# A two-block transformer kernel: turn order of attention matmuls, and work moved inside the first mixer

### What does this kernel compute?

```python
# first block, mixer (512 latent tokens, 256 context tokens, width 1024)
mod_l = (silu(c) @ w_mod[i] + b_mod[i])            # 6 x 1024: shift, scale, gate, twice
p_l = modulate(rmsnorm(h_lat, norm1), sh1_l, sc1_l) @ w_in
y_c, s_f, s_b = ssd_bidir(xs_c, b_c, c_c, dtf_c, dtb_c, a_f, a_b, h0, h0)
y_l, _, _ = ssd_bidir(xs_l, b_l, c_l, dtf_l, dtb_l, a_f, a_b, s_f, s_b)
o_ssd_l = ssd_output(y_l, xs_l, z_l, ssd_d, ssd_norm)
o_hy_l = hyena(p_l[..., OFF_HY:], ..., filt_l, hy_filt_bias, hy_norm, rows)
h_lat = h_lat + g1_l * (concatenate([o_ssd_l, o_hy_l], -1) @ w_out)

# even layer, banded attention: 8 query heads, 2 key heads of 64, window 128
s_band = einsum('bnqhgd,bnkhd->bnhgqk', qb, kb) * scale      # masked to |q-k| <= 128
s_ctx = einsum('bnqhgd,bchd->bnhgqc', qb, k_ctx) * scale
p = softmax(concatenate([s_ctx, s_band, sink_col], -1), -1)
o = einsum(p_ctx, v_ctx) + einsum(p_band, vb)

# odd layer: 8 heads, two softmaxes (t = 0, 1) of 64 dims each
s = einsum('bqhtd,bkhtd->bthqk', q, k) * HEAD_DIM ** -0.5
p = softmax(s, -1)
a = p[:, 0] - lam * p[:, 1]
o = einsum('bhqk,bkhe->bqhe', a, v)                          # e = 128
```

### What was edited?

In the input projection the modulation products of columns 24 to 39 leave VectorE's loop (16 passes over 128x1024 weights, which only later stages use) and are done in the output projection instead, with their loads. The decay sums of the state-space part (`ssdE`), their exponentials and the weights `wd4` are computed inside the input projection's loop, no longer after it, and GpSimd's and TensorE's `everyone` waits around ssd1 become waits for single counts. In the first Hyena round two of the four folds go from GpSimd to VectorE. Two half output projections are issued before the last inverse transform instead of after it.

In the attention helper the pieces of an odd unit's two score tiles are issued in turn, after both tiles' banks are free. Their operands lie on partitions 0 to 63 and 64 to 127. In banded attention the units of the two key heads stand next to each other, their value products are issued in turn into the two partition halves of one bank, and that bank is copied out once with 128 rows, where there were two copies with 64 rows. A third buffer for turned weights is added to the even layer.

```diff
+        if j == 6:
+            b0, b1 = B.take("ssdE0"), B.take("ssdE1")
+            pe.wait_ge(V.at("dt"), B.free("ssdE0"), B.free("ssdE1"))
+            for n, mk in enumerate(["le", "ge", "gt", "lt", "ones", "ones"]):
+                o = b0[:, 96 * n:96 * n + 96] if n < 5 else b1[:, 0:96]
+                i = mm(e, o, k.sq[mk], k.a[:, :, 16 * (n % 2):16 * (n % 2) + 16])
+            i.then_inc(*P.up("ssdE"))
...
-        step(24 + j)
+        if j == 9:
+            dv.wait_ge(A.at("ssdE"), V.now())
+            for d in range(2):
+                e.tensor_tensor(k.wd4[:, d], k.dt[:, :, 16 * d:16 * d + 16], k.E5[:, 1, d], ALU.mult).then_inc(*V.up("wd", d))
...
+        if j == 7:
+            ac.wait_ge(P.at("ssdE"))
+            e.activation(k.Eflat[:, 0:480], B.of("ssdE0")[:, 0:480], AF.Exp).then_inc(*A.up())
+            B.over("ssdE0", A.now())
+            e.activation(k.Eflat[:, 480:576], B.of("ssdE1")[:, 0:96], AF.Exp).then_inc(*A.up("ssdE"))
+            B.over("ssdE1", A.now())
...
@@ -605,13 +625,7 @@
 
 def tensor_ssd(k, pe):
     e, P, V, A, G, B, S = pe.e, k.P, k.V, k.A, k.G, k.B, k.sq
-    everyone(k, pe, "inproj")
-    b0, b1 = B.take("ssdE0", 1, SIX), B.take("ssdE1", 1, SIX)
-    pe.wait_ge(B.free("ssdE0"), B.free("ssdE1"))
-    for n, mk in enumerate(["le", "ge", "gt", "lt", "ones", "ones"]):
-        o = b0[:, 96 * n:96 * n + 96] if n < 5 else b1[:, 0:96]
-        i = mm(e, o, S[mk], k.a[:, :, 16 * (n % 2):16 * (n % 2) + 16])
-    i.then_inc(*P.up("ssdE"))
+    pe.wait_ge(V.at("xT", 11))
     for d, order in ORDERS:
         for st, c in enumerate(order):
             xw = k.xws[(5 * d + st) % 2]
...
-        pe.wait_ge(B.free(("CB", c)))
+        pe.wait_ge(A.at("end", "inproj"), B.free(("CB", c)))
         for g in range(4):
             i = mm(e, bank[:, 128 * g:128 * g + 128], k.B3[:, g, cs], k.C3[:, g, cs])
         i.then_inc(*P.up("CB", c))
         for d in range(2):
             bank = B.take(("off", c, d), 2, SIX)
-            pe.wait_ge(B.free(("off", c, d)))
+            pe.wait_ge(V.at("end", "ssd1"), B.free(("off", c, d)))
...
-    ac.wait_ge(P.at("ssdE"))
-    e.activation(k.Eflat[:, 0:480], B.of("ssdE0")[:, 0:480], AF.Exp).then_inc(*A.up())
-    B.over("ssdE0", A.now())
-    e.activation(k.Eflat[:, 480:576], B.of("ssdE1")[:, 0:96], AF.Exp).then_inc(*A.up("ssdE"))
-    B.over("ssdE1", A.now())
     A.name("end", "ssd1")
-    everyone(k, ac, "ssd1")
+    ac.wait_ge(P.at("end", "ssd1"))
...
-    everyone(k, po, "inproj")
     n = 0
     for d, order in ORDERS:
-        po.wait_ge(V.at("wd", d))
+        po.wait_ge(V.at("wd", d), V.at("xT", 7))
         for st, c in enumerate(order):
             xw = k.xws[n % 2]
             xs = k.xl3[:, c, :] if c < 4 else k.xc3[:, c - 4, :]
-            po.wait_ge(P.at("st", *divmod(n - 2, 5)) if n > 1 else None)
+            po.wait_ge(P.at("st", *divmod(n - 2, 5)) if n > 1 else P.at("used", ("win", 23)) if n else P.at("xT", 11))
             e.tensor_tensor(v3(xw, 64), v3(xs, 64), bc(k.wd4[:, d, c], 2, [128, 16, 64]), ALU.mult).then_inc(*G.up("xw", d, st))
             n += 1
     G.name("end", "ssd1")
...
             filters(n + 1)
+        else:
+            out_half(k, pe, 0, 0)
+            out_half(k, pe, 1, 0)
         for j in range(4):
-            bank = B.take(("inv", n, j))
+            bank = B.take(("inv", n, j), 1, EIGHT if n < 3 else (2, 3, 4, 5, 6, 7))
...
@@ -1001,6 +1011,10 @@
                     B.over(("fil", n, 2 * i + u, c), V.now())
             R.over(("dec", n, i), V.now())
             V.name("PQ", n, i)
+            if n == 0:
+                dv.wait_ge(V.now())
+                e.tensor_tensor(k.fO[:, i, :], PQ[1], PQ[3], ALU.add).then_inc(*V.up())
+                e.tensor_tensor(k.fO[:, 2 + i, :], PQ[1], PQ[3], ALU.subtract).then_inc(*V.up("fO", i))
 
     def fold(n):
         hf, od = ORDER_HY[n]
...
             e.tensor_tensor(k.fE[:, i, :], PQ[0], PQ[2], ALU.add).then_inc(*G.up())
-            e.tensor_tensor(k.fE[:, 2 + i, :], PQ[0], PQ[2], ALU.subtract).then_inc(*G.up())
+            e.tensor_tensor(k.fE[:, 2 + i, :], PQ[0], PQ[2], ALU.subtract).then_inc(*G.up("fE", n, i))
+            if n == 0:
+                continue
             e.tensor_tensor(k.fO[:, i, :], PQ[1], PQ[3], ALU.add).then_inc(*G.up())
             e.tensor_tensor(k.fO[:, 2 + i, :], PQ[1], PQ[3], ALU.subtract).then_inc(*G.up("fold", n, i))
 
...
+        B.take(("out", j), 1, (0, 1) if j in (0, 1, 6, 7) else (2, 3, 4, 5))
+        pe.wait_ge(B.free(("out", j)))
+    w, x = R.of(("wout", j, i2)), (k.z3, k.x2)[i2]
+    pe.wait_ge(R.at(("wout", j, i2)))
+    for q in range(8):
+        if i2 and j == 0:
+            pe.wait_ge(V.at("hyn", "x2", q))
+        i = mm(e, B.of(("out", j)), w[:, 128 * q:128 * q + 128], x[:, q, :], i2 == 0 and q == 0, i2 == 1 and q == 7)
+    i.then_inc(*P.up("out", j, i2))
+    R.over(("wout", j, i2), P.now())
 
 
 def tensor_out(k, pe):
-    e, P, V, B, R = pe.e, k.P, k.V, k.B, k.R
-
-    def half(j, i2):
-        if i2 == 0:
...
-            tensor_back(k, pe, "hyn", m, k.KK[0:16, 512 + 128 * m:640 + 128 * m], k.KK[0:16, 0:512], (6, 7))
+    out_half(k, pe, 4, 0)
+    back(0)
+    back(1)
+    out_half(k, pe, 5, 0)
+    for m in range(2, 8):
+        back(m)
     for j in range(6):
-        half(j, 1)
+        out_half(k, pe, j, 1)
     for j in (6, 7):
-        half(j, 0)
-        half(j, 1)
-    P.name("end", "out")
+        out_half(k, pe, j, 0)
+        out_half(k, pe, j, 1)
+    k.P.name("end", "out")
 
 
...
+        R.over(("wmod", j), V.now())
+
     vector_means(k, dv, "hyn", 8, 16, k.KK[:, 0:512])
     e.tensor_copy(v3(k.KK[0:16, 512:1536], 64), bc(k.sq["ident"][0:16, 0:16], 2, [16, 16, 64])).then_inc(*V.up())
+    step(24)
+    step(25)
...
+    for n in range(8):
+        dv.wait_ge(P.at("hyn", "back", n))
+        e.scalar_tensor_tensor(out=k.x2[:, n, :], in0=k.x2[:, n, :], scalar=k.vec["hy_norm"][:, n:n + 1], in1=B.of(("hyn", "back", n)),
+                               op0=ALU.mult, op1=ALU.mult).then_inc(*V.up("hyn", "x2", n))
+        B.over(("hyn", "back", n), V.now())
+    step(26)
+    step(27)
     dv.wait_ge(k.xin[0].at(2))
     for j in range(8):
+        for i in STEPS_OUT[j]:
+            step(i)
         dv.wait_ge(P.at("out", j, 1))
         e.scalar_tensor_tensor(out=k.h[:, j, :], in0=B.of(("out", j)), scalar=k.mod1[:, 16 + j, 0:1], in1=k.h[:, j, :],
...
         pe.wait_ge(ready(i))
-        for w, pieces in enumerate(u.pieces):
-            bank = B.take((key, "s", i, w), 1 if u.n <= 512 else 2, SIX)
+        banks = [B.take((key, "s", i, w), 1 if u.n <= 512 else 2, SIX) for w in range(at.two)]
+        for w in range(at.two):
             pe.wait_ge(B.free((key, "s", i, w)))
-            for q, kk, c, n in pieces:
-                ins = mm(e, bank[:, c:c + n], q, kk)
-            ins.then_inc(*P.up(key, "s", i, w))
+        for j in range(len(u.pieces[0])):
+            for w in range(at.two):
+                q, kk, c, n = u.pieces[w][j]
+                ins = mm(e, banks[w][:, c:c + n], q, kk)
...
     def values(i):
-        u, pt = at.units[i], at.pt(i)
+        u = at.units[i]
+        if u.with_next:
+            return
         name = (key, "o", u.key)
         if name not in B.use:
             B.take(name, 1, (6, 7))
             pe.wait_ge(B.free(name))
-        ob = B.of(name)[u.p0:u.p0 + u.rows, u.col:u.col + 128]
-        pe.wait_ge(A.at(key, "pt", i), V.at(key, "pt", i) if u.n > 512 else None)
-        for c, v in enumerate(u.vals):
-            ins = mm(e, ob, v, pt[:, 128 * c:128 * c + 128], c == 0, c == len(u.vals) - 1)
-        ins.then_inc(*P.up(key, "o", i))
+        both = (i - 1, i) if u.with_prev else (i,)
+        for j in both:
+            pe.wait_ge(A.at(key, "pt", j), V.at(key, "pt", j) if u.n > 512 else None)
+        for c in range(len(u.vals)):
+            for j in both:
+                t = at.units[j]
+                ob = B.of(name)[t.p0:t.p0 + 64 if len(both) > 1 else t.p0 + t.rows, u.col:u.col + 128]
+                ins = mm(e, ob, t.vals[c], at.pt(j)[:, 128 * c:128 * c + 128], c == 0, c == len(u.vals) - 1)
+        ins.then_inc(*P.up())
+        for j in both:
+            P.name(key, "o", j)
 
     for i in range(N + 3):
...
+    f.PT = [m.take("PT", 768) for _ in range(2)] + [f.rope[:, 1024:1792]]
     f.qb, f.kb = [m.take("qb", 768) for _ in range(2)], [m.take("kb", 768) for _ in range(2)]
     f.c96, f.s96, f.c128, f.s128 = (f.rope[:, 512 * i:512 * i + 512] for i in range(4))
...
@@ -2318,11 +2376,11 @@
             units.append(Unit([pieces], 96 ** -0.5, vals if lat else vals[4:],
                               (o, p0, 64, 128 * (qt % 4), 512 if lat else 256, (h, lat), qt in (3, 5))))
     for i in range(4):
-        for kv in range(2):
...
-            ps = slice(p0, p0 + 64)
-            sk = k.row["sink"][:, i + 4 * kv:i + 4 * kv + 1]
-            for qt in range(6):
+        for qt in range(6):
+            for kv in range(2):
```

(128 more changed lines are left out.)

### Where does the old version spend its time?

How to read it: one execution, slowest core, us unless ns; L and a number is a source line. 1 busy time by engine, 2 the same in 40 slices (tenths; PEclk the granted TensorE clock), 3 DMA queues, 4 the chain that set the end, 5 groups by cost and what they waited for, 6 DMA issues and landing times.

```text
span 4891.1 us, 51544 instructions
## 1 busy us (share of the span) xinstructions
PE 4485.7 (92%) x20694; PEld 3480.8 (71%) x20694; DVE 2607.1 (53%) x4637; ACT 1507.8 (31%) x2531; POOL 1739.5 (36%) x958
## 2 busy tenths in 40 slices
PE   7878988987789999999999899997999979998998
PEld 3767745466568888888888776665888857765886
DVE  4775745159867766655444425654434350484334
ACT  3212211034752322322223234443222231343222
POOL 2244333025954444445444321002222216103442
PEclk9988999998899999999999999988999989998999
DMA  6310200221355545455443200001222112102331
GB/s 220 104 60 14 109 30 18 77 75 52 138 211 181 172 164 176 157 170 176 161 141 107 91 31 20 9 10 43 65 61 69 57 35 61 35 1 61 99 95 48
DMA packets 170618, 440.79 MB, mean 90 GB/s; under 512 B 12203, under 2 KB 78955, under 8 KB 167436
## 3 DMA queue, kind: packets, MB, share of 16 engines
q1 hardware_dynamic: 168060, 422.61, 26.0%
q0 software_dynamic: 2320, 14.88, 0.8%
HBM read 401.79 MB, written 35.65 MB: 89 GB/s over the span
## 4 chain that ended last, share of the span: by engine, by line
PE 67%; DVE 11%; POOL 3%; ACT 2%; issue 1%; DMA 0%; DVEq 0%; ACTq 0%; POOLq 0%
PE psum L254 18%; PE psum L255 18%; PE psum L256 18%; PE psum L260 11%; POOL o L1554 2%; DVE st L2163 2%; PE psum L281 1%; DVE o L1447 1%; DVE Pd L2189 1%; DVE X L1836 0%; ACT P L2234 0%; DVE ffl L1776 0%; DVE o L1449 0%; DVE Pe L2187 0%; DVE rstd L1816 0%
## 5 line engine op out<-in xcount | busy, mean ns | idle before, releaser
L244 POOL TENSOR_TENSOR pair<-raw_ring,pair 128x1024 fp32r<-128x1024 f32 x502 | 1242.7, 2489 | 2052.5 <-ACT pair L236 2052.4
L236 ACT CAST pair<-raw_ring 128x1024 fp32r<-128x1024 f32 x502 | 509.9, 1045 | 372.3 <-PE psum L256 318.9
L254 PE MATMUL psum<-pfh,pair 128*128 128x512 f32 x1152 | 451.6, 392 | 27.3 <-POOL pair L244 25.2
L1629 DVE SCALAR_TENSOR_TENSOR h<-psum,mods,h 128x512 f32<-128x512 f32 x512 | 370.6, 747 | 162.6 <-PE psum L256 160.7
L255 PE MATMUL psum<-pfl,pair 128*128 128x512 f32 x1152 | 449.7, 390 | 0.0
L256 PE MATMUL psum<-pfh,pair 128*128 128x512 f32 x1152 | 449.4, 390 | 0.0
L254 PE MATMUL psum<-ffh,pair 128*128 128x512 f32 (+1 forms) x1056 | 378.0, 358 | 46.5 <-DVE ffl L1776 46.5
L254 PE MATMUL psum<-Ah,pair 128*128 128x512 f32 x1024 | 399.7, 390 | 10.4 <-DVE h L1629 4.9
L255 PE MATMUL psum<-Al,pair 128*128 128x512 f32 x1024 | 399.6, 390 | 0.0
L256 PE MATMUL psum<-Ah,pair 128*128 128x512 f32 x1024 | 399.5, 390 | 0.0
L255 PE MATMUL psum<-ffl,pair 128*128 128x512 f32 (+1 forms) x1056 | 378.1, 358 | 0.0
(11 more groups left out here) (542 smaller groups left out, 9124.7 us busy)
## 6 DMA issues: line engine op xcount, KB each, us to landing
raw_ring<-wmod SPq DMA_DIRECT2D x144, 512.0 KB, 5.3
raw_ring<-peeru SPq DMA_DIRECT2D x128, 512.0 KB, 4.2
raw_ring<-peerv SPq DMA_DIRECT2D x128, 512.0 KB, 4.2
gates<-stage SPq DMA_DIRECT2D x16, 2048.0 KB, 6.3
Gb<-gates SPq DMA_DIRECT2D x32, 1024.0 KB, 9.3
raw_ring<-win SPq DMA_DIRECT2D x48, 512.0 KB, 4.3
raw_ring<-wgate SPq DMA_DIRECT2D x44, 512.0 KB, 3.6
raw_ring<-wup SPq DMA_DIRECT2D x44, 512.0 KB, 3.6
```

What stands on the lines that cost most here:

```text
L236: ac.e.copy(self.pair(t)[0], k.R.of(t)).then_inc(*k.A.up("hi", t))
L244: po.e.tensor_tensor(lo, k.R.of(t), hi.bitcast(F), ALU.subtract).then_inc(*k.G.up("lo", t))
L254: e.matmul(out, w[0], x[0], start=first, stop=False, skip_group_check=True)
L1629: e.scalar_tensor_tensor(out=h[:, j, :], in0=B.of(("down", gi, j)), scalar=m[:, 40 + j, 0:1], in1=h[:, j, :], op0=ALU.mult, op1=ALU.add).t ...
```

### What were the times without the change?

| what | value |
|---|---|
| median of 3 runs | 4901.4 us (4896.05 to 4908.92) |
| profiled execution, its own time | 4892.95 us |
| its span | 4891.1 us |
| TensorE (PE) busy | 4485.7 us, 92% |
| VectorE (DVE) busy | 2607.1 us, 53% |
| ScalarE (ACT) busy | 1507.8 us, 31% |
| GpSimd (POOL) busy | 1739.5 us, 36% |
| chain that ended last | PE 67%, DVE 11%, POOL 3%, ACT 2% |
| 4250 to 4350 us, odd attention | PE 100.0 us, DVE 92.09 us busy |
| 3150 to 3250 us, banded attention | PE 90.40 us, DVE 64.36 us busy |

### What happened to the run time?

The edit hardly moved the run time (-0.3%).

In runs on the same chips the changed kernel takes 4882.27 us (median of 11, 4874.61 to 4887.31) and the kernel before 4896.98 us (median of 11). The ratio is 0.997, with a 95% interval of 0.9959 to 0.998: faster by 14.7 us, where 48 us were forecast.

The account below looks back on a forecast made before the run. It took VectorE to pace the input projection and fill odd attention (92 of 100 us), and banded attention as a cross-engine chain. Mixer 39 us and banded 12 gained, odd 3 lost: 4901.4 - 39 - 12 + 3 = 4853 us, range 4828 to 4882.

Parts of the forecast that it names:

- The modulation products: First mixer's input projection: VectorE sets the pace, so taking out 16 products of 1.22 us saves 14 us (up to 19.5).
- The decay sums moved into the loop: After the input projection's loop: with them done early, the first state copy follows the loop's end near 300, 11 us less.
- Hyena: First mixer: two folds on VectorE cut an 11.1 us wait by 5; half projections fill a 10.4 us gap, net 9.
- Banded attention: Even layer: eight copies fewer, about 1.1 us VectorE wait each, plus the subtraction and overlapping value products, give 12 us.
- Odd attention: Odd layer: scores wait for the second exponential; with full overlap a unit stays near 4.9 to 5.0 us, 3 us lost.

### Why was the prediction wrong?

It forecast 4853 us (48 us less) with a range of 4828 to 4882. The kernel gained 14.7 us (4896.98 to 4882.27 us), the right way, but a third of the forecast, and just above the range. The main cause is in the first mixer's input projection: 25 us were expected there up to the first state copy, and 0.3 us came (159.8 us before, 159.5 after). Two things of about equal weight did it: the modulation products taken out of the loop were worth at most 3.5 us and not 14, and TensorE got a new wait of 10.09 us. From the loop's first silu to its last it was 147.1 us before and 158.7 after: the turn with the new wait grew by 10.7 us, another turn by 3.0, and the rest shrank by 2.1. From the last silu to the state copy 11.9 us were won.

**The modulation products, forecast 14 us: the step was wrong.** It held that VectorE sets the pace of the convolution loop, so 16 products of 1.22 us each would come off it. TensorE's wait for the silu was real, but it didn't show that VectorE was full. The loop is a ring: convolution on VectorE, silu on ScalarE, cast of the next weights, raw copy, next convolution. VectorE idles in it while ScalarE works, and the product lay in that hole: in a turn with it VectorE still waited 0.69 us for the raw copy, in one without it 1.75 us. With the 16 products put back alone, a turn stayed at 10.2 us. In the loop they cost 1.3 us (2.6 us without the turn of the long wait, which varied by 1.3), to the state copy 3.5 us. So 10.5 us of this term never existed.

**The decay sums moved into the loop, forecast 11 us: right in itself, and paid for in a place the forecast didn't look at.** It held that the state copy could follow the loop's end near 300 us, and took for granted that the loop would still end there. The copy does follow the last silu by 0.8 us instead of 12.7, but that silu starts at 307.5 us instead of 299.6. And the move created a new wait. The sums occupy a bank of the ring that the projections use, and ScalarE reads it only after the silu of a convolution still under way. TensorE needed the bank for the next projection and stood 10.09 us; that turn took 20.9 us instead of 10.1. With ScalarE's two exponentials issued ahead of that silu the wait was 1.92 us, the turn 11.3 us, and the way from the first silu to the state copy 149.9 us, against 159.5; the kernel took 4874.9 us, with the kernel before at 4893.7 in the same series. A second price is GpSimd's early `xw`: beside it two of VectorE's convolution steps took 2.29 us each instead of 0.78, 3.0 us in one turn. With `xw` held back until the loop's end they took 0.78 us again, but the state copy came 2.1 us later in its sequence.

The Trainium skill, "SBUF — State Buffer", section "Who interferes with whom", says that a VectorE instruction with two inputs from SBUF contends with a GpSimd instruction that reads SBUF. The trace agrees: these steps read two tensors in SBUF, the two beside `xw` took 2.27 us, and the other 62 of that size in the loop 0.75.

**Hyena, forecast 14 us: right.** VectorE taking two folds cut a wait of 11.1 us to 7.4 and the stretch by 3.8 us (forecast 5); the half projections filled the 10.4 us hole ahead of the last inverse, and the stretch lost 8.5 us (forecast 9). Both stretches came out the same, within 0.1 us, in all seven kernels that have these edits.

**Banded attention, forecast 12 us: right in direction, 7.3 us measured.** TensorE's busy time fell by 17 us, but its mean granted clock fell too, from 0.82 to 0.77. The same instructions took 151.3 to 160.7 us in five other kernels, so one execution holds this term to some 5 us only. The products did overlap: 16 of them took 1.09 us in turn and 1.55 us with one head's after the other's, both at the full clock. But with one head's first the whole stage was shorter (147.3 us, one run, at a granted clock of 0.93), so what the overlap was worth to the stage stays open, and so does the share of the copies.

**Odd attention, forecast -3 us: the right reason, mis-sized, -9.4 us measured.** Waiting for both banks puts the scores behind the second exponential, and a unit took 5.13 us, against a forecast of 4.9 to 5.0 and 4.87 before: 32 times 0.26 is 8.3 us. With the old order put back alone the stage took 151.3 us instead of 160.2, and the kernel 4866.3 us (median), against 4893.7 for the kernel before in the same series. The forecast also held that turn order makes the overlap. It doesn't here: with both waits first and the tiles one after the other the block took 1.57 us, in turn 1.56. So turn order bought nothing in this place. Both waits in front make the block short, and they cost more than it saves: VectorE had 137.6 us of work in the stage's 150.8 and didn't wait for scores, and now it waits 0.36 us a unit.

The Trainium skill, "TensorE: Matmul & The Clock Gate", section "Part 3: Packing small matmuls — row/col tiling", says that products in different row groups run at the same time. The trace agrees: eight of them took 1.57 us together, against 2.79 us when a wait parted the tiles. It also says that matmuls start in strict program order; the run with one head's value products after the other's shows otherwise by its recorded starts: the first product of the second head began at 3168.99 us, ahead of the last three of the first head, from 3169.10 us on.

### What carries over to other kernels?

An engine that others wait for isn't thereby full: before taking work off it, follow one turn of the loop and see whether that work lies in the turn or in a hole. When an operation moves into a loop, ask which bank it holds, when its reader comes in program order, and who needs the bank next: here 10 us went that way, and the reader placed ahead of one silu gave them back. Interleaving for overlap can cost more than it gives if it gathers the waits of both tiles in front of both.

### What did the runs show of the hardware?

- Score tiles in two row halves overlapped when issued one after the other, if neither waited: eight passes in 1.57 us. Value products in two column halves overlapped less: of ten a head, seven started alone about 0.1 us apart, and three among the other head's. In turn all of them overlapped (16 in 1.09 us against 1.55, full clock).
- Blocks of 20 value products in turn took 2.35 to 2.40 us in the changed kernel, at half the granted clock, and 20 in sequence 2.02 us at full clock: there the clock outweighed the overlap.
- Four convolution steps of 128x512 on VectorE took 3.11 us alone, and two took 4.58 us beside GpSimd's 128x1024 product of two SBUF tensors.
- The instructions of banded attention ran at mean granted clocks from 0.72 to 0.77 of full speed in six kernels with the changed order, and took 151.3 to 160.7 us; with one head's value products after the other's it was 0.93 and 147.3 us in the one execution there is.
